# A state-space scan whose decays come from running-sum rows broadcast through DRAM

### Which function is being tuned?

```python
def ssd_scan(x, dt, A, Bm, Cm):
    ...
    a = jnp.moveaxis(dtc * A.reshape(N_GROUPS, HEADS_PER_GROUP), 2, -1)
    a_cs = jnp.cumsum(a, axis=-1)
    xdt = xc * dtc[..., None]

    causal = jnp.tril(jnp.ones((CHUNK, CHUNK), dtype=bool))
    decay = jnp.exp(jnp.where(causal, a_cs[..., :, None] - a_cs[..., None, :], -jnp.inf))
    cb = jnp.einsum('bclgn,bcsgn->bcgls', Cc, Bc)
    y_diag = jnp.einsum('bcgls,bcgrls,bcsgrp->bclgrp', cb, decay, xdt)
```

### Which lines change?

The sum between two tokens is now the difference of two running sums. Two small matmuls form the running sums of 32 heads as rows, ScalarE copies them out, and GpSimd writes them to DRAM. For each step one DMA, issued by ScalarE, broadcasts the step's 8 rows of 128 to all 128 partitions (512 KB); GpSimd adds a mask of large negative numbers above the diagonal; ScalarE takes the exponential head by head, with minus the running sum of the row's own token as its bias. `ssd_au`, the two mask matmuls of a step and the masking of C·B are gone, and the z tiles alternate between the two banks that come free.

```diff
-        au = at(S0, 2, HPG, BLK)
+        cumbc = at(S0, 2, HPG, BLK)
-        cbm = at(S0 + 4096, 2, BLK)
+        smask = at(S0 + 4096, BLK)
...
         def z_bank(it):
-            return bank[5 if it else 3]
+            return bank[it % 2 if it else 3]
+
+        def cum_of(it):
+            return bass.AP(cum_rows.tensor, it * HPG * BLK, [[0, P], [1, HPG * BLK]])
...
# GpSimd
+            pool.wait_ge(cumT_saved, 1)
+                for g in range(G):
+                    pool.dma_start(cum_rows[g].rearrange("c h l -> h c l"), cumT[HPG * g:HPG * g + HPG, :, :]).then_inc(cum_out, 16)
+            pool.wait_ge(zeros_set, 2)
+            def cum_mask(it):
+                pool.wait_ge(cumbc_in[it % 2], 16 * (it // 2) + 16)
+                pool.tensor_tensor(cumbc[:, it % 2, :, :], cumbc[:, it % 2, :, :],
+                                   smask.unsqueeze(1).to_broadcast([P, HPG, BLK]), ALU.add).then_inc(cumbc_ready, 1)
+            for it in range(7):
+                cum_mask(it)
             for n in range(1, 7):
                 rsqrt(n)
+                if n == 1:
+                    cum_mask(7)
...
# ScalarE
             act.wait_ge(cum_ready, 1)
+            sc.activation(cumT[0:SH, :, :], bank[6][0:SH, 0:2 * BLK].rearrange("p (c l) -> p c l", c=2), ACT.Copy).then_inc(cumT_saved, 1)
+            ch.link(sc.activation(ncum, bank[7][:, 0:96], ACT.Copy, scale=-1.0))
             sc.activation(decays[:, :, :, :], bank[7][:, 0:288].rearrange("p (a c h) -> p a c h", a=3, c=3),
...
             def ssd_exp(it):
-                act.wait_ge(seg_ready, it + 1)
+                g, c = divmod(it, 2)
+                act.wait_ge(cumbc_ready, it + 1)
                 if it >= 2:
                     act.wait_ge(y_ready, it - 1)
-                for j in range(2):
-                    ins = sc.activation(em[:, it % 2, 4 * j:4 * j + 4, :],
-                                        bank[j][:, :].rearrange("p (h l) -> p h l", h=4), ACT.Exp)
-                    if j:
-                        ins.then_inc(e_ready, 1)
+                for h in range(HPG):
+                    n = 32 * (c + 1) + HPG * g + h
+                    ins = sc.activation(em[:, it % 2, h, :], cumbc[:, it % 2, h, :], ACT.Exp, bias=ncum[:, n:n + 1])
+                ins.then_inc(e_ready, 1)
+                if it + 2 < 8:
+                    act.wait_ge(e_ready, it + 1)
+                    act.dma_start(cumbc_at(it + 2), cum_of(it + 2)).then_inc(cumbc_in[it % 2], 16)
...
# VectorE
+            ch.link(v.tensor_scalar(smask, tri_gt, NEG, None, ALU.mult))
...
-            def ssd_au(it):
...
-                done(v.tensor_tensor(au[:, it % 2, :, :],
...
+                dve.wait_ge(cb_ready, it + 1)
                 dve.wait_ge(e_ready, it + 1)
-                ch.link(v.tensor_tensor(cbm[:, it % 2, :], cb_bank(it)[:, 0:BLK], tri_le, ALU.mult))
                 done(v.tensor_tensor(em[:, it % 2, :, :], em[:, it % 2, :, :],
-                                     cbm[:, it % 2, :].unsqueeze(1).to_broadcast([P, HPG, BLK]), ALU.mult), m_ready, it + 1)
+                                     cb_bank(it)[:, 0:BLK].unsqueeze(1).to_broadcast([P, HPG, BLK]), ALU.mult), m_ready, it + 1)
...
# TensorE
+            for c in range(2):
+                ins = mm(bank[6][0:SH, BLK * c:BLK * c + BLK], aa[:, SH * (c + 1):SH * (c + 2)], tri_le, True, True)
             ins.then_inc(cum_ready, 1)
...
-            def ssd_seg(it):
+            def ssd_cb(it):
...
-                pe.wait_ge(au_ready, it + 1)
                 if it >= 1:
-                    pe.wait_ge(e_ready, it)
                     pe.wait_ge(m_ready, it)
-                mm(cb_bank(it)[:, 0:BLK], bT[:, g, t0:t0 + BLK], cT[:, g, t0:t0 + BLK], True, True)
-                for j in range(2):
-                    ins = mm(bank[j][:, :], tri_gt, au[:, it % 2, 4 * j:4 * j + 4, :], True, True)
-                ins.then_inc(seg_ready, 1)
+                mm(cb_bank(it)[:, 0:BLK], bT[:, g, t0:t0 + BLK], cT[:, g, t0:t0 + BLK], True, True).then_inc(cb_ready, 1)
```

More of the change, by code:

```diff
@@ L115, in hybrid_layer @@
         dts = sb("dts", [P, 7, 96])
-        dt, aa = dts[:, 0, :], dts[:, 1, :]
+        dt, aa, ncum = dts[:, 0, :], dts[:, 1, :], dts[:, 5, :]
         decays = sb("decays", [P, 3, 3, SH])
@@ L146, in hybrid_layer @@
         dtT = at(6400, NT)
+        cumT = at(6400, 2, BLK)
         logit = at(R + 10560, 2, 2, LK)
@@ L217, in hybrid_layer @@
         bias_rows = nc.dram_tensor("bias_rows", (HEADS, 2, VL), F32, kind="Internal").ap()
+        cum_rows = nc.dram_tensor("cum_rows", (G, 2, HPG, BLK), F32, kind="Internal").ap()
         slot_loaded = [sem(f"slot_loaded{i}") for i in range(SLOTS)]
@@ L232, in hybrid_layer @@
             "rows_T", "cols_saved", "tab_ready", "avec_ready", "avec_saved"))
+        cumT_saved, cum_out, cumbc_ready, cumbc_in = sem("cumT_saved"), sem("cum_out"), sem("cumbc_ready"), [sem(f"cumbc_in{i}") for i in range(2)]
         a_ready, cum_ready, decay_ready, alog_exp, nabs_ready, dt_exp = (sem(n) for n in (
@@ L240, in hybrid_layer @@
                              "st0_ready", "st0_saved", "z_ready", "z_saved"))
-        au_ready, seg_ready, e_ready, m_ready, y_ready, y_done, yn_ready = (sem(n) for n in (
-            "au_ready", "seg_ready", "e_ready", "m_ready", "y_ready", "y_done", "yn_ready"))
+        cb_ready, e_ready, m_ready, y_ready, y_done, yn_ready = (sem(n) for n in (
+            "cb_ready", "e_ready", "m_ready", "y_ready", "y_done", "yn_ready"))
         gate_ready, gate_saved, branch_used, gsig_ready, m_done, h_ready, h_done = (sem(n) for n in (
@@ L358, in z_bank, with cumbc_at @@
         def z_bank(it):
-            return bank[5 if it else 3]
+            return bank[it % 2 if it else 3]
+        def cum_of(it):
+            return bass.AP(cum_rows.tensor, it * HPG * BLK, [[0, P], [1, HPG * BLK]])
+        def cumbc_at(it):
+            return cumbc[:, it % 2, :, :].rearrange("p h l -> p (h l)")
         def cb_bank(it):
@@ L520, in _ @@
                 pool.dma_start(toep[:, :, NT + META:LK], toeplitz(BLK + META, 1, BLK)).then_inc(toep_in, 16)
+            pool.wait_ge(cumT_saved, 1)
+            with nc.allow_non_contiguous_dma(reason="rows of 512 bytes"):
+                for g in range(G):
[7 more added lines that the diff above has]
+                cum_mask(it)
             for n in range(1, 7):
                 rsqrt(n)
+                if n == 1:
+                    cum_mask(7)
                 if n == 2:
@@ L686, in ssd_exp @@
             def ssd_exp(it):
-                act.wait_ge(seg_ready, it + 1)
+                g, c = divmod(it, 2)
+                act.wait_ge(cumbc_ready, it + 1)
                 if it >= 2:
                     act.wait_ge(y_ready, it - 1)
-                for j in range(2):
-                    ins = sc.activation(em[:, it % 2, 4 * j:4 * j + 4, :],
-                                        bank[j][:, :].rearrange("p (h l) -> p h l", h=4), ACT.Exp)
-                    if j:
-                        ins.then_inc(e_ready, 1)
+                for h in range(HPG):
[5 more added lines that the diff above has]
+                    act.dma_start(cumbc_at(it + 2), cum_of(it + 2)).then_inc(cumbc_in[it % 2], 16)
             act.wait_ge(gate_saved, 8)
+            act.wait_ge(logit_done, 16)
+            act.wait_ge(cum_out, G * 16)
+            for it in range(2):
+                act.dma_start(cumbc_at(it), cum_of(it)).then_inc(cumbc_in[it], 16)
             for i in range(24 + 5):
@@ L928, in xdecay0 @@
                                      sc_(decays[0:META, 1, 0, 8 * g:8 * g + 8]), ALU.mult), xdec0_ready, g + 1)
-            def ssd_au(it):
-                g, c = divmod(it, 2)
-                if it >= 2:
-                    dve.wait_ge(seg_ready, it - 1)
-                done(v.tensor_tensor(au[:, it % 2, :, :],
-                                     aa[:, 32 * (c + 1) + 8 * g:32 * (c + 1) + 8 * g + 8].unsqueeze(2).to_broadcast([P, HPG, BLK]),
-                                     tri_le.unsqueeze(1).to_broadcast([P, HPG, BLK]), ALU.mult), au_ready, it + 1)
             dve.wait_ge(decay_ready, 1)
@@ L945, in _ @@
                     xdecay0((i - 4 - 8) // 4)
-                if i in (20, 21):
-                    ssd_au(i - 20)
             def heads(v_, h0=0):
@@ L1005, in _ @@
             for it in range(8):
-                if it + 2 < 8:
-                    ssd_au(it + 2)
                 ssd_post(it)
@@ L1362, in z_tile @@
                 t0 = META + BLK * c
-                if it >= 1:
-                    pe.wait_ge(z_saved, it)
+                if it >= 2:
+                    pe.wait_ge(z_saved, it - 1)
                 for h in range(2):
@@ L1398, in _ @@
                 if i == 25:
-                    pe.wait_ge(tile_saved, T_Y)
-                    ssd_seg(0)
+                    ssd_cb(0)
                 if i - 5 >= 11 and (i - 5 - 8) % 4 == 3:
@@ L1417, in ssd_y @@
                 ins.then_inc(y_ready, 1)
```

(5 more changed lines are left out.)

### What does the profiler show before the change?

The page is one execution under the profiler, slowest core; times in us unless marked ns, Lnnn a source line. Parts: engine busy times, 40 slices in busy tenths (PEclk is TensorE's granted clock), DMA queues, the critical chain, the costliest instruction groups (busy, mean ns, idle before and its releaser), DMA issues.

```text
span 1437.3 us, 18509 instructions
## 1 busy us (share of the span) xinstructions
PE 1323.2 (92%) x7320; PEld 685.9 (48%) x7320; DVE 396.8 (28%) x951; ACT 261.1 (18%) x582; POOL 21.9 (2%) x32
## 2 busy tenths in 40 slices
PE   6999999899999799999889998999889998999897
PEld 3887787555787433433333333333333333333332
DVE  1055466577313521211211121111211121111212
ACT  3124333344300211111111111111111111111111
POOL 3000000000000000000000000000000000000000
PEclk9999999999999889999999999999999999999999
DMA  9932343133774589999999999999999999999993
GB/s 232 258 101 93 112 142 122 59 84 92 254 236 165 218 352 427 429 429 429 428 429 428 429 429 428 429 428 429 428 429 428 429 429 430 427 429 429 429 382 164
DMA packets 88014, 464.26 MB, mean 323 GB/s; under 512 B 21138, under 2 KB 56182, under 8 KB 63372
## 3 DMA queue, kind: packets, MB, share of 16 engines
q1 hardware_dynamic: 85888, 457.79, 79.3%
q0 software_dynamic: 1744, 5.61, 1.4%
q10 hardware_dynamic: 348, 0.41, 0.1%
HBM read 462.42 MB, written 1.10 MB: 322 GB/s over the span
## 4 chain that ended last, share of the span: by engine, by line
PE 51%; DMA 43%; DVE 3%; ACT 2%; issue 1%; SPq 0%; POOL 0%; DVEq 0%; POOLq 0%; ACTq 0%
PE bank L1191 49%; DMA ring<-in_w 43%; DMA arena<-in_meta 1%; PE bank L1218 0%; PE bank L1280 0%; ACT arena L608 0%; PE bank L1455 0%; PE bank L1532 0%; PE bank L1282 0%; DVE arena L869 0%; ACT arena L753 0%; ACT arena L560 0%; DVE arena L1052 0%; DVE arena L1050 0%; DVE arena L810 0%
## 5 line engine op out<-in xcount | busy, mean ns | idle before, releaser
L1191 PE MATMUL bank<-ring,arena 128*64 128x512 f32 (+3 forms) x2296 | 577.0, 612 | 73.5 <-DMA ring<-in_w 69.1
L1191 PE MATMUL bank<-arena 128*128 128x64 bf16 (+8 forms) x3333 | 413.3, 373 | 10.5 <-DVE arena L1078 4.1
L1191 PEld LDWEIGHTS bank<-ring,arena 128*64 128x64 f32 (+2 forms) x2296 | 202.9, 147 | 408.0 <-issue 341.2
L1191 PEld LDWEIGHTS bank<-arena 128*128 128x128 bf16 (+4 forms) x3333 | 197.5, 126 | 227.7 <-issue 207.3
L1191 PE MATMUL bank<-arena,ring 128*128 128x256 f32 (+1 forms) x1184 | 270.3, 387 | 2.6 <-ACT decays L600 1.0
L1191 PEld LDWEIGHTS bank<-arena,ring 128*128 128x128 f32 x1184 | 223.7, 191 | 39.5 <-issue 1.4
L1123 DVE TENSOR_SCALAR arena<-bank 128x256 f32<-128x256 f32 x64 | 27.1, 423 | 707.7 <-PE bank L1191 707.7
L758 ACT ACTIVATE arena<-arena 128x256 f32<-128x256 f32 x64 | 26.7, 417 | 396.1 <-DVE arena L1123 396.1
L765 ACT ACTIVATE arena<-bank 128x512 f32<-128x512 f32 x32 | 19.1, 597 | 310.2 <-PE bank L1191 310.2
L758 ACT ACT_TABLE_LOAD x32 | 41.1, 1283 | 0.7
L1106 DVE TENSOR_SCALAR arena<-squares,arena 128x128 f32<-128x128 f32 x66 | 19.9, 344 | 36.0 <-PE bank L1532 36.0
(11 more groups left out here) (220 smaller groups left out, 539.1 us busy)
## 6 DMA issues: line engine op xcount, KB each, us to landing
ring<-in_w SPq DMA_DIRECT2D x128, 2048.0 KB, 25.4
arena<-in_w SPq DMA_DIRECT2D x64, 2048.0 KB, 29.2
ring<-in_w_in SPq DMA_DIRECT2D x30, 1024.0 KB, 5.4
ring<-in_w_ssm SPq DMA_DIRECT2D x8, 1024.0 KB, 5.7
ring<-in_w_in SPq DMA_DIRECT2D x16, 256.0 KB, 7.5
ring<-in_w_att SPq DMA_DIRECT2D x16, 256.0 KB, 6.5
ring<-in_w_out SPq DMA_DIRECT2D x4, 1024.0 KB, 4.9
arena<-bias_rows POOLq DMA_DIRECT2D x1, 2048.0 KB, 13.5
```

The source lines that it names most:

```text
L1191: return tn.matmul(o, lhsT, rhs, start=first, stop=last, skip_group_check=True)
```

### What were the times without the change?

| what | value |
|---|---|
| PE busy | 1323.2 us (92%) |
| DVE busy | 396.8 us (28%) |
| ACT busy | 261.1 us (18%) |
| POOL busy | 21.9 us (2%), 32 instructions |
| chain that ended last | PE 51%, DMA 43%, DVE 3%, ACT 2% |
| PE's wait for the exponentials of the running sums (L600), at 92.6 us | 1.03 us |
| ACT, two exponentials of 128x512 in a step (L691) | 1.09 us |
| ACT, eight activations of 128x128 in a row (L736) | 2.17 us |
| POOL, memset of 128x512 (L534) | 0.53 us |

### What was expected?

TensorE was taken to pace the state-space loop, VectorE close behind and pacing after the change. About 4 us gained, less 0.8 and 1.0, left about 2; 3 us allowed for GpSimd's additions gave no change: 1440 us, 1434 to 1448.

### Faster or slower?

The edit cost 0.64% of the run time.

The changed kernel takes 1448.21 us (median of five runs, 1445.91 to 1450.65) where the kernel before takes 1439.05 us in runs on the same chip: a ratio of 1.0064, 95% interval 1.0054 to 1.0075. It is 9.2 us slower. Its runs lie 4.7 us apart, the five of the kernel before 1.2 us. The profiled execution took 1449.78 us, its span is 1447.9 us, 10.6 us more than before.

A forecast was written before the change was run, and what follows sets the result against it.

The forecast's parts named there:

- strongest way to slower: In the loop, all six mask additions stop VectorE for their 2 us: 12 us more, less 2 gained, 1449 us.
- the term for the mask additions: GpSimd's mask additions, estimated at 1 to 2 us each, six inside the loop, may hold up VectorE; 3 us allowed.
- The rule that was named: The skill's statement that VectorE with two SBUF inputs and GpSimd block each other; the forecast said no row shows it.
- the 1.7 us saved per step: TensorE's loss of work per loop step, mostly unavailable because VectorE's chain, nearly as long, loses only the 0.32 us C·B mask.
- the running sums would cost TensorE about 1.0 us: TensorE's wait for the decays, 1.03 us before, grows about 1.0 us by copies of the sums and two matmuls.
- the first output would come later: First exponentials, in eight instructions instead of two, delay the first output about 0.8 us (2.17 against 1.09, less 0.3).
- The 4 us forecast for the seven transitions: Loop steps alternately 0.3 and 0.9 us shorter: 4 x 0.3 + 3 x 0.9, about 4 us gained.
- the forecast of 1437 us for the kernel without interference: The whole kernel's time if none of GpSimd's mask additions stops VectorE: 1437 us.
- some 2 us gained by the end of the loop: What is left of the loop's 4 us after the later first output (0.8) and longer decay wait (1.0).

### Why was the prediction wrong?

**The outcome's cause.** The kernel became slower because GpSimd's mask additions, 2.35 us each, stop VectorE when they meet its elementwise operations on SBUF, on the chain that paces the loop and the convolution stage, and because TensorE's granted clock falls in the waits that this causes. With the same eight additions on GpSimd, only delayed into VectorE's idle time, the kernel took 1438.24 us; with the additions on VectorE 1437.66 us; as changed it took 1448.21 us (the kernel before 1439.53 in the runs of the first two, 1439.05 in those of the third). The cost is thus some 10.5 to 11 us. In the profiled execution, which took 1449.78 us, it adds up to about 12.2: 4.0 in the convolution stage and 4.8 and 3.5 in two loop steps.

**Forecast: no change, 1440 us, 1434 to 1448 us.** The result lies 0.2 us above the range, and 0.6% above the kernel before. The range ended below 1449 us, which the forecast itself gave for its strongest way to slower.

**The step that failed** was the term for the mask additions, estimated at 1 to 2 us each and allowed for with 3 us in all. It failed in three ways. Their length was taken from a memset of half the size, 0.53 us; measured are 2.35 us. Only the six additions inside the loop were counted; the two in the convolution stage alone cost 4.0 us, 2.4 as TensorE's wait and 1.6 through the clock. And each stop was priced at its own 2 us, without what TensorE does after the wait: in the two loop steps that were hit VectorE lost 2.0 us each, TensorE's wait grew by 2.0 and 1.8 us, and the output matmuls behind it took 5.91 instead of 3.13 us and 5.63 instead of 3.99. With matmuls put into those waits and nothing else changed the kernel took 1443.79 us, so about half the loss is the clock. The Trainium skill, TensorE: Matmul & The Clock Gate, "What's actually happening", says that idleness throttles the matmul clock and activity releases it; the trace agrees, with the granted clock at 0.76 around the longest wait and at 1.00 when matmuls fill it.

**The way named as the strongest to slower** was that all six additions of the loop stop VectorE for 2 us each, 12 us. The size was near by luck, the composition was not: of the loop's six additions only two hit the chain in the profiled execution, the others met idle time or operations with a PSUM input. The missing part came from the convolution stage and the clock.

**The rule that was named.** The Trainium skill, SBUF — State Buffer, "Who interferes with whom", says that a VectorE instruction with two SBUF inputs contends with a GpSimd instruction that reads SBUF, and that one with at most one SBUF input, outside the modes that use two ports, does not. The trace agrees: 0.69 us became 2.70 for two SBUF inputs, and an operation with a PSUM input issued at 356.99, inside the addition from 355.23 to 357.57, took its 0.69 us. The prediction had the rule and still allowed 3 us for what cost 10.5 to 11. It also said that no row of the kernel before shows it, and one does: GpSimd's small `rsqrt`, issued just after a VectorE operation with two SBUF inputs began, took 2.07 us, and 1.01 us where VectorE idled (kernel before):

```profile
342.13 1.23 DVE L934 TENSOR_TENSOR arena<-dts,squares 128x1024 f32<-128x1024 f32 x1
...
342.18 2.07 POOL L497 TENSOR_TENSOR rstd<-ssq,half_neg 128x4 f32<-128x4 f32 x1 [312.75 <-DVE ssq L971]
375.04 1.01 POOL L497 TENSOR_TENSOR rstd<-ssq,half_neg 128x4 f32<-128x4 f32 x1 [30.78 <-DVE ssq L971]
```

**What was right.** That the chain through VectorE would take over from TensorE's matmuls, so that most of the 1.7 us saved per step could not be had: with the additions on VectorE all seven transitions together are 3.7 us shorter (80.07 instead of 83.78 us from VectorE's first reading of the first output to that of the last). That the running sums would cost TensorE about 1.0 us ahead of the attention: in the changed kernel it is 1.1 us (2.93 instead of 1.84 us from the running sums to the work behind them). That the first output would come later: 0.8 us forecast, and in the changed kernel its matmuls start 1.1 us later for this and take 0.3 us longer.

**What was luck.** The 4 us forecast for the seven transitions rest on a slip: for every second step the forecast puts 8.0 + 3.7 us in place of 12.3 and calls this 0.9 us less; it is 0.6, and the sum then gives 3 us. Measured for the two kinds of step are 0.28 to 0.33 and 0.79 us. And the forecast of 1437 us for the kernel without interference was met (1437.66 and 1438.24 us), but not by the sum that gave it. That sum has some 2 us gained by the end of the loop; in the profiled executions of these two kernels the work behind the loop starts at 368.29 and 368.68 us, against 368.72 before. Counted from the running sums, which these executions reached 0.3 and 0.6 us later, that is 0.7 us gained. What the first output lost, 1.9 us with the additions on VectorE, was more than the 0.8 forecast. Another 1.1 and 1.0 us of these executions' gain lie in matmuls of the first expert, which the change does not touch: they took 4.18 and 4.19 us instead of 5.24, at a granted clock of 0.93 and 0.89 instead of 0.74 from 508 to 515 us. Why the clock differed there was not tested.

### What carries over to other kernels?

Before work is moved to GpSimd beside a busy VectorE, look at what VectorE runs at that moment: here operations with two SBUF inputs waited for the rest of the GpSimd instruction, those with one input in PSUM did not, so the moment of the GpSimd work mattered more than its amount. When a change makes TensorE wait in a stage that it used to fill, price the clock's fall with the wait: here it about doubled the loss. An addition that GpSimd makes in 2.35 us cost nothing on VectorE (1.23 us), because VectorE was waiting there anyway.

### What did the runs show of the hardware that was not expected?

A VectorE operation with a single SBUF tensor and per-partition scalars was stopped as well: the `TENSOR_SCALAR` of 128x272 took 1.14 us instead of 0.42 while GpSimd added. The Trainium skill, SBUF — State Buffer, "Who interferes with whom", lists `tensor_scalar` among the operations that can take both ports, which fits.

The stop works both ways, as the kernel before already showed. With the additions on VectorE, GpSimd's small `rsqrt` (128x4) at 342.89 began just after VectorE's addition at 342.83 and took 2.07 us; the same instruction later in that kernel, with VectorE idle, took 1.01.

The changed kernel's times also scatter more (4.7 us between its runs; 2.4 us with all additions delayed). That additions fall on or beside the chain from run to run would explain it, but this was not tested.
